# Gate tile in two passes, and the parameter and cache transposes behind the first head tiles

**Profile.** How to read it: one execution, slowest core, us unless ns; L and a number is a source line. 1 busy time by engine, 2 the same in 40 slices (tenths; PEclk the granted TensorE clock), 3 DMA queues, 4 the chain that set the end, 5 groups by cost and what they waited for, 6 DMA issues and landing times.

```text
span 1224.0 us, 19221 instructions
## 1 busy us (share of the span) xinstructions
PE 1194.0 (98%) x7512; PEld 1118.3 (91%) x7512; DVE 858.6 (70%) x1522; ACT 450.7 (37%) x667; POOL 21.7 (2%) x37
## 2 busy tenths in 40 slices
PE   8999999999999999999998999979999999999997
PEld 7998999899999999999998998778988989899896
DVE  5644469887987989897655444976666666667677
ACT  5442243124323422331147223443525336254352
POOL 2000000000000000200000000000000000000000
PEclk9999999999999999999999999989999999999999
DMA  8342362344226213422322126123213231332323
GB/s 233 117 109 77 102 164 70 104 127 110 69 86 192 62 50 108 135 78 70 81 75 67 55 76 234 69 90 100 92 64 121 69 121 36 120 121 70 103 78 147
DMA packets 147834, 123.97 MB, mean 101 GB/s; under 512 B 13615, under 2 KB 131591, under 8 KB 147762
## 3 DMA queue, kind: packets, MB, share of 16 engines
q1 hardware_dynamic: 125138, 99.03, 27.4%
q10 hardware_dynamic: 22624, 23.95, 5.9%
HBM read 106.13 MB, written 16.83 MB: 100 GB/s over the span
## 4 chain that ended last, share of the span: by engine, by line
PE 84%; DVE 9%; ACT 3%; issue 2%; DMA 1%; SPq 0%; DVEq 0%; ACTq 0%; POOLq 0%; POOL 0%
PE out L417 40%; PE out L2317 15%; PE bank L2356 9%; PE out L2356 6%; PE bank L2004 5%; DVE CV L1254 4%; PE bank L1999 3%; PE out L2267 2%; PE bank L2267 2%; DVE WK L1254 2%; DVE WK L1251 1%; DVE WL L346 1%; DMA WK<-in_x_prompt 1%; PE out L398 1%; ACT CV L733 1%
## 5 line engine op out<-in xcount | busy, mean ns | idle before, releaser
L417 PE MATMUL out<-XH,WH 128*128 128x320 f32 (+1 forms) x1024 | 239.6, 315 | 0.0
L417 PE MATMUL out<-XH,WL 128*128 128x320 f32 (+1 forms) x1024 | 237.4, 313 | 0.0
L417 PE MATMUL out<-XL,WH 128*128 128x320 f32 (+1 forms) x1024 | 237.1, 313 | 0.0
L1254 DVE SCALAR_TENSOR_TENSOR CV<-WK,cwu,CV 128x512 f32<-128x512 f32 x480 | 226.5, 543 | 0.0
L417 PEld LDWEIGHTS out<-XH,WH 128*128 128x128 f32 x1024 | 171.3, 189 | 5.0 <-issue 4.8
L417 PEld LDWEIGHTS out<-XL,WH 128*128 128x128 f32 x1024 | 172.4, 188 | 1.8 <-issue 1.3
L417 PEld LDWEIGHTS out<-XH,WL 128*128 128x128 f32 x1024 | 172.0, 188 | 1.5 <-issue 1.3
L346 DVE TENSOR_TENSOR WL<-ST,WH 128x1024 fp32r<-128x1024 f32 x85 | 104.5, 1230 | 83.7 <-ACT WH L338 82.5
L338 ACT ACTIVATE WH<-ST 128x1024 fp32r<-128x1024 f32 x85 | 89.6, 1055 | 114.8 <-PE out L417 58.9
L767 ACT ACTIVATE WK<-out 128x640 f32<-128x640 f32 (+1 forms) x56 | 39.8, 710 | 202.1 <-PE out L417 200.6
L1251 DVE TENSOR_TENSOR WK<-out,WK 128x512 f32<-128x512 f32 (+3 forms) x82 | 44.8, 567 | 59.7 <-PE out L417 39.9
(11 more groups left out here) (252 smaller groups left out, 2137.6 us busy)
## 6 DMA issues: line engine op xcount, KB each, us to landing
ST<-in_w_in SPq DMA_DIRECT2D x65, 512.0 KB, 4.1
ST<-in_w_ff SPq DMA_DIRECT2D x32, 1024.0 KB, 5.2
WK<-in_state_mlstm_C ACTq DMA_DIRECT2D x32, 256.0 KB, 3.8
o_C_sample<-WK ACTq DMA_DIRECT2D x32, 256.0 KB, 2.7
WK<-in_x_prompt SPq DMA_DIRECT2D x8, 512.0 KB, 7.2
ST<-in_w_branch_m SPq DMA_DIRECT2D x8, 512.0 KB, 4.2
ST<-in_w_branch_c SPq DMA_DIRECT2D x8, 512.0 KB, 4.1
ST<-in_w_out SPq DMA_DIRECT2D x8, 512.0 KB, 3.6
```

The source lines that it names most:

```text
L417: last = pe.matmul(out[s][:, h, 0:H], w[:, s, kk, :], x[:, kk, h * H:(h + 1) * H], start=(m < 2), stop=(m >= len(ms) - 2))
L1254: return dve.scalar_tensor_tensor(o, x, s, y, op0, op1)
```

**Old kernel.**

| what | value |
|---|---|
| median of 3 runs | 1223.79 us |
| span of the profiled execution | 1224.0 us |
| TensorE busy, share of the span | 1194.0 us, 98% |
| VectorE busy | 858.6 us, 70% |
| ScalarE busy | 450.7 us, 37% |
| share of the chain that ended last, TensorE | 84% |
| 20 to 30 us: TensorE busy, granted clock | 9.44 us, 1.00 |
| 30 to 35 us: TensorE busy, granted clock | 3.56 us, 0.76 |
| 35 to 40 us: TensorE busy, granted clock | 5.00 us, 0.90 |
| 40 to 45 us: TensorE busy, granted clock | 5.00 us, 1.00 |

**Reference program.**

```python
hin = rmsnorm(x, g_pre_mix)
z = hin @ w_in                                   # (656 frames x 1024) @ (1024 x N_IN)
it = z[..., OFF_I:OFF_F] + bif[:M_HEADS]          # 4 input gates
lf = log_sigmoid(z[..., OFF_F:OFF_CA] + bif[M_HEADS:])   # 4 forget gates
k = heads(z[..., OFF_K:OFF_V]) * DH ** -0.5       # head tiles: 128 columns each
padded = concatenate([conv_buf, u], axis=1)       # conv_buf is the cache of 30 frames
cv = depthwise_conv_valid(padded, conv_w, conv_b)
```

**Change tried.** The gate tile loads only its 8 columns. Their high and low parts lie side by side in one stationary matrix of 128 columns (8 high, 8 low, the rest zeroed once), so a pass gives both products, and two passes (XH, XL) take the place of three. Its result has 16 rows; the four-row groups of the low part are moved by two more small transfers and added to the high ones by VectorE, which adds the product of low weights and low activations too. The loads of head tiles 1 and 2 are issued ahead of the vectors and the cache. The transposes of the parameters and of the first half of the cache stand behind the first head tile, those of the second half behind the second; their copies on ScalarE move into the head's order of work.

```diff
--- before.py
+++ after.py
@@ -205,7 +205,7 @@
     gpf = x2q
     mis = sb("mis", [P, 16])
     pmask, wsp, ghd = mis[:, 0:2], mis[:, 2:4], mis[:, 4:6]
-    mhalf, bif, onesd = mis[:, 6:12], mis[0:2 * HEADS, 12:13], mis[:, 13:14]
+    mhalf, bif, onesd = mis[:, 6:12], mis[0:4 * HEADS, 12:13], mis[:, 13:14]
     gpb = CVF[:, P + 3 * D + DH:P + 4 * D + DH]
     VEC = ["g_pre_mix", "g_headnorm", "conv_b", "ln_g", "ln_b", "g_post_mix", "g_pre_ffn", "g_post_ffn"]
 
@@ -230,11 +230,13 @@
             o = rb + min(i, 2) * T
             return WK[0:HEADS, o:o + T]
         o = (2, 3, 4, 5, 6).index(i) * T
-        return CVF[0:HEADS, o:o + T]
-
-    GI8 = WK[0:2 * HEADS, rb:rb + T]
+        return GLR[0:HEADS, o:o + T]
+
+    GI16 = WK[0:4 * HEADS, rb:rb + T]
     r9 = rb + 3 * T
-    assert 5 * T <= 6 * T2
+    assert 5 * T <= 5 * D
+    NG = 2 * HEADS
+    wg_raw, wg_hi, wg_lo = ST[:, 0, :, 0:NG], WH[:, 0, :, 0:NG], WH[:, 0, :, NG:2 * NG]
     m0r = WK[0:HEADS, r9:r9 + NB + NPC + 1]
     wlr = WK[0:HEADS, r9 + 16:r9 + 29]
     wld = WK[0:HEADS, r9 + 32:r9 + 84].rearrange("p (h j) -> p h j", h=HEADS)
@@ -387,16 +389,14 @@
         s, H = n.par % 2, half(n)
         for h, ready in ((0, 4), (1, 6)):
             pe.wait_ge(sem("xh"), ready)
-            for i, (w, x) in enumerate(((WH, XH), (WL, XH), (WH, XL))):
+            for i, x in enumerate((XH, XL)):
                 if i == 0:
-                    pe.wait_ge(sem("w_hi"), val(n) + 1)
-                elif i == 1:
                     pe.wait_ge(sem("w_lo"), val(n) + 1)
                 else:
                     pe.wait_ge(sem("xl"), ready)
                 for kk in range(KT):
-                    last = pe.matmul(out[s][:, h, 0:H], w[:, s, kk, :], x[:, kk, h * H:(h + 1) * H],
-                                     start=(i == kk == 0), stop=(i == 2 and kk == KT - 1))
+                    last = pe.matmul(out[s][:, h, 0:H], WH[:, s, kk, :], x[:, kk, h * H:(h + 1) * H],
+                                     start=(i == kk == 0), stop=(i == 1 and kk == KT - 1))
         last.then_inc(sem("tile_done"), 1)
 
     def gemm(pe, n, xh, xl, gaps=(), rhs_ready=None):
@@ -557,9 +557,12 @@
             frames(xtok0, "xin", FIRST[:2])
             dma(gpb, a["g_pre_mix"].to_broadcast([P, D]), "gpb")
             frames(xtok0, "xin", FIRST[2:])
-            load_tile(sp, N(0), w_in, 0, OFF_I)
-            dma(bif[:, :], a["b_if"].rearrange("o h -> h o"), "smalls", True)
+            dma(wg_raw, w_in[:, 0:KT, OFF_I:OFF_I + NG], "ld0", True)
+            sp.wait_ge(sem("v_consts"), 1)
+            dma(bif[0:NG, :], a["b_if"].rearrange("o h -> h o"), "smalls", True)
             dma(m0r[:, 0:NB], a["state_mlstm_m"].rearrange("o b h -> (o h) b"), "smalls", True)
+            for r in range(2):
+                load_tile(sp, N(N_HEADS0 + r), w_in, 0, OFF_K + r * P)
             for i, nm in enumerate(VEC):
                 dma(CVF[KT * i:KT * i + KT, 0:P], a[nm].rearrange("o (k p) -> (o k) p", p=P), "vecs")
             dma(CVF[0:CONV_W, P:P + D], a["conv_w"][0], "vecs")
@@ -574,6 +577,8 @@
                 cols = [o + x * P for o in (OFF_K, OFF_Q, OFF_V, OFF_O) for x in range(2)]
                 cols += [o + x * P for x in range(2) for o in (OFF_CB, OFF_CA)]
                 for r, col in enumerate(cols):
+                    if r < 2 and first:
+                        continue
                     if r == 7 and first:
                         sp.wait_ge(sem("cache_out"), 16)
                         sp.wait_ge(sem("rows_out"), 32)
@@ -752,14 +757,17 @@
 
             for j in range(3):
                 x_hi(j)
-            hi(N(0))
+            act.wait_ge(sem("ld0"), 16)
+            copy(wg_hi, wg_raw, "w_hi")
             for j in range(3, 6):
                 x_hi(j)
             hi(N(1))
-            act.wait_ge(sem("t_par"), 1)
-            copy(prm[:, :], B6[:, 0:64], "prm_ready")
-            copy(n0t[:, :, :], B6[:, 64:128].rearrange("p (j b) -> p j b", j=2), "prm_ready")
-            copy(cwt[:, :, :], B7[:, 0:KT * CONV_W].rearrange("p (k w) -> p k w", k=KT), "prm_ready")
+
+            def params():
+                act.wait_ge(sem("t_par"), 1)
+                copy(prm[:, :], B6[:, 0:64], "prm_ready")
+                copy(n0t[:, :, :], B6[:, 64:128].rearrange("p (j b) -> p j b", j=2), "prm_ready")
+                copy(cwt[:, :, :], B7[:, 0:KT * CONV_W].rearrange("p (k w) -> p k w", k=KT), "prm_ready")
 
             def evac(n, o, fn=ACT.Copy, **kw):
 
@@ -777,13 +785,15 @@
 
             act.wait_ge(sem("smalls"), 32)
             act.wait_ge(sem("tile_done"), 1)
-            act.activation(two(GI8), gout(N(0))[0:2 * HEADS], ACT.Identity, bias=bif[:, 0:1]).then_inc(sem("of0"), 1)
+            act.activation(two(GI16), gout(N(0))[0:2 * NG], ACT.Identity, bias=bif[:, 0:1]).then_inc(sem("of0"), 1)
             act.wait_ge(sem("of0"), 1)
-            act.dma_start(row(1), WK[HEADS:2 * HEADS, rb:rb + T]).then_inc(sem("f_rows"), 16)
-            cache_copies(0)
-            cache_copies(4)
-            act.wait_ge(sem("cache_sb"), KT)
-            act.dma_start(d_cache, xc).then_inc(sem("cache_out"), 16)
+            for to, j in ((1, 1), (4, 2), (5, 3)):
+                act.dma_start(row(to), WK[j * HEADS:(j + 1) * HEADS, rb:rb + T]).then_inc(sem("f_rows"), 16)
+
+            def cache_store():
+                act.wait_ge(sem("cache_sb"), KT)
+                act.dma_start(d_cache, xc).then_inc(sem("cache_out"), 16)
+
             def rows_log():
                 act.wait_ge(sem("r_nabs"), 1)
                 copy(row(3), row(3), "r_e", ACT.Exp)
@@ -906,9 +916,15 @@
                     epilogue_root(i - 1)
                 evac(n, two(k[:, 0, :]), scale=DH ** -0.5)
                 hi(n + 2)
+                if first:
+                    params()
+                    cache_copies(0)
                 states_in(i)
                 evac(n + 1, two(k[:, 1, :]), scale=DH ** -0.5)
                 hi(n + 3)
+                if first:
+                    cache_copies(4)
+                    cache_store()
                 if not first:
                     exp_weights(i)
                     epilogue_out(i - 1)
@@ -1258,6 +1274,8 @@
             dve.memset(mv[:, :, :], 0.0)
             dve.memset(colA[:, :, :], 0.0)
             dve.memset(onesd[:, :], 1.0)
+            dve.memset(bif[:, :], 0.0)
+            dve.memset(WH[:, 0, :, :].bitcast(F32), 0.0)
             dve.memset(qzo[:, :, :], 0.0).then_inc(sem("qz"), 1)
             V.link(dve.memset(up[:, :, 0:PAD], 0.0))
             dve.memset(ones[:, :], 1.0).then_inc(sem("v_consts"), 1)
@@ -1293,17 +1311,17 @@
             x_scaled(4)
             x_lo(2)
             x_scaled(5)
-            lo(N(0))
+            dve.wait_ge(sem("w_hi"), 1)
+            tt(wg_lo, wg_raw, wg_hi.bitcast(F32), ALU.subtract).then_inc(sem("w_lo"), 1)
             for j in range(3, 6):
                 x_lo(j)
             lo(N(1))
 
-            dve.wait_ge(sem("prm_ready"), 3)
-
             def rows_b():
 
-                dve.wait_ge(sem("t_cache"), KT)
-                dve.wait_ge(sem("f_rows"), 16)
+                dve.wait_ge(sem("f_rows"), 48)
+                V.inc(tt(row(0), row(0), row(4), ALU.add))
+                V.link(tt(row(1), row(1), row(5), ALU.add))
                 V.link(dve.tensor_scalar(row(2), row(1), 0.0, None, ALU.min))
                 stt(row(3), row(2), 2.0, row(1), ALU.mult, ALU.subtract).then_inc(sem("r_nabs"), 1)
                 dve.wait_ge(sem("r_e"), 1)
@@ -1361,6 +1379,7 @@
                    ident[0:HEADS, 0:HEADS].unsqueeze(2).to_broadcast([HEADS, HEADS, 13]), ALU.mult).then_inc(sem("wld"), 1)
 
             def rows_columns():
+                dve.wait_ge(sem("prm_ready"), 3)
                 dve.wait_ge(sem("t_cols"), 1)
                 dve.tensor_copy(colA[0:NMETA, :, 0:3], B4[0:NMETA, 0:12].rearrange("p (x h) -> p h x", h=HEADS)
                                 ).then_inc(sem("cols"), 1)
@@ -2020,13 +2039,15 @@
                        "t_x" if kk == KT - 1 else None)
                 keep_busy(4)
             gemm_first(pe, N(0))
-            pe.wait_ge(sem("vecs"), 16 * (len(VEC) + 2))
-            tr(B6[:, 0:64], CVF[0:64, 0:P])
-            for j in range(2):
-                tr(B6[:, 64 + 32 * j:96 + 32 * j], CVF[0:32, P + D + P * j:P + D + P * j + P])
-            for kk in range(KT):
-                tr(B7[:, CONV_W * kk:CONV_W * kk + CONV_W], CVF[0:CONV_W, P + P * kk:2 * P + P * kk],
-                   "t_par" if kk == KT - 1 else None)
+
+            def params():
+                pe.wait_ge(sem("vecs"), 16 * (len(VEC) + 2))
+                tr(B6[:, 0:64], CVF[0:64, 0:P])
+                for j in range(2):
+                    tr(B6[:, 64 + 32 * j:96 + 32 * j], CVF[0:32, P + D + P * j:P + D + P * j + P])
+                for kk in range(KT):
+                    tr(B7[:, CONV_W * kk:CONV_W * kk + CONV_W], CVF[0:CONV_W, P + P * kk:2 * P + P * kk],
```

(13 more changed lines are left out.)

**Effect.** New time over old: 1.0216, so slower.

The changed kernel takes 1250.57 us (median of 4 runs, 1250.04 to 1251.06), the kernel before 1223.76 us beside it: ratio 1.0216, 95% interval 1.0203 to 1.0229. That is slower by 26.8 us; the forecast was 1226, range 1221 to 1231. The profiled executions have spans of 1249.1 and 1224.0 us, 25.1 us apart. The rest of the 26.8 lies within the scatter: single runs of the kernel before lie between 1221 and 1226 us, and the profiled one is among the longer ones.

What follows compares the result with a forecast made beforehand. The prediction took TensorE to set the kernel's end; 0 us by tile 2, 1 us of cache transposes and 1 us of lower clock made about 2 us lost, carried to the end: 1226 us, range 1221 to 1231.

Steps and rivals of the forecast that it cites:

- The gate tile: Opening, on TensorE: 32 matmuls cost about 4.85 us in place of 7.26 for 48, ending near 26.1 us.
- the 2 us of the opening: Opening: 0 by tile 2's start, 1 us between tiles 2 and 3, 1 us of lower clock, carried to the end.
- the eight microseconds of the forecast: Opening: head tile 1 runs from about 26.1 to 33.3 us instead of starting at 34.19; expected given back before tile 2.
- The wait for the copies: Before head tile 2: TensorE, done at 34.3 us, stands 7 us until ScalarE's cache copies are ready near 41.3 us.
- The moved gate rows: Row chain in the opening: three DMA issues instead of one, with about 2 us for landing.
- The lower clock: After TensorE's long stand in the opening: a lower clock for a while, counted as 1 us more.
- The first cache transposes: Before head tile 2: four, from copies ready near 41.3 us to about 42.4 us, when tile 2 started before.
- the first exponential, 34.2 us: Row chain in the opening: VectorE frees it near 34.2 us, after issues, landing, two added 0.83 us sums, minimum and negation.
- The second half of the cache transposes: Between head tiles 2 and 3 on TensorE: now stands there and costs about 1 us.
- The way to the other side: Opening: rows come before tile 1 ends, copies are not held up, about 4 us stay won, 1220 us; no separate chance.

**Why the prediction was wrong.**

The prediction took the opening for all that the change touches, summed 2 us lost there and carried this to the end. The measured loss is 26.8 us, outside the range (1250.6 us, not 1221 to 1231). In the profile 6.7 us of it are lost in the opening and 19.5 us in the loop over heads 1 to 3, which the prediction did not look at.

**The main cause: where the loop's code stands.** The change drops 16 matmuls and their weight loads from TensorE's code ahead of the loop over heads 1 to 3. Since then each of the two turns back of the loop stalls TensorE twice (3.4 and 2.4 us at the first turn, 3.2 and 3.8 at the second) with nothing to wait for that the profile shows, and what follows runs at a lower clock for a while (granted clock 0.65 from 277 to 285 us, 1.00 before the change). A pass takes 123.6 and 123.9 us in place of 114.04: 19.5 us for two turns. The queue that carries TensorE's instructions has 65 packets in place of 48; from 262 to 491 us, two passes, the old kernel fetched none and the changed one 16, one of them in each stall. With 32 idle instructions put in, so that the loop stood where it had stood, the changed kernel took 1229.7 us and the passes 114.05. With nothing changed but 32 instructions fewer ahead of the loop, the old kernel took 1245.3 us against 1224.1, passes of 123.9 us (and about 2 us in its opening). The step that failed was carrying the 2 us of the opening to the end: the loop, whose code is not edited, was put at nothing without a word, and it cost 19.5 us.

The Trainium skill, "Runtime: NRT & Kernel Launch", section "Instruction fetch mechanics", says that an engine's instruction memory (128 KiB for TensorE) is refilled in blocks of 16 KiB, 256 instructions, and that a taken branch whose target is not in the current two-page window waits for a fetch. The traces agree with the block: 0.79 MB in 48 packets is 16 KB each, and with 224 instructions put in ahead of the loop, 256 past the bad place, the passes of the old kernel took 125.0 and 124.3 us. The same section also calls the memory two lines without a cache's benefit; for TensorE the traces speak against that, as the old kernel ran two passes of 114 us without one packet on that queue.

**The gate tile** was to cost about 4.85 us for 32 matmuls and did (7.26 for 48 before), and head tile 1 was to follow at once, which held too: it started at 26.28 us in place of 34.19, the eight microseconds of the forecast.

**The wait for the copies** was named rightly as what gives the gain back, but the sum, 2 us lost by tile 3, was too small: 6.7 us were lost by tile 5, 4.0 of them by the start of tile 2 (46.14 us against 42.14), where the forecast had none. Three of its terms were mis-sized. The moved gate rows were allowed about 2 us to land, and the last of the three transfers took 5.02 us in the profiled run (3.8 and 4.0 with 32 and 64 idle instructions put in), while the next weight tiles were loading. The lower clock was to cost 1 us; head tile 2 took 9.23 us in place of 7.2, so 2. The first cache transposes were to take 1.1 us and took 1.83 at the low clock (granted 0.50). The time at which VectorE was to free the first exponential, 34.2 us, comes out of the prediction's terms only with 0.6 us for each of the two added issues, which it does not say; at the 1.20 us that it names they give about 35.4. The added issues took 0.6 us, so no error came of it. That the order on ScalarE is the reason for the stand is shown: with the copies moved ahead of the exponentials and logarithm of the gate rows, and the loop's code put back, the kernel took 1221.9 us, 0.19% under the kernel before (interval 0.08 to 0.30%), against 1229.7 without that move.

**The second half of the cache transposes** between tiles 2 and 3 was put at 1 us and took 0.82, as forecast in the main.

**The way to the other side** (rows ready before tile 1 ends, 4 us won) did not come by itself. The run with the copies ahead of the gate rows and the loop put back won 3.3 us in place of 4, not because the rows were ready sooner, but because the copies no longer waited for them.

What stays open: how many blocks TensorE keeps. By an estimate from the program (a split matmul or transpose as 2 instructions, a plain float32 matmul as 4, everything else as 1), the loop has about 1650 instructions, 6.4 blocks, and can touch seven or eight by its place; the trace shows 1579 matmuls and weight loads in a pass of the old kernel, with waits and branches not among them. That seven are kept and eight are not would fit every run here; it was not tested with a loop of another size. Open too is what sets the length of a stand, 2.4 to 4.5 us: the loads of the next pass keep the DMA engines 82% busy from 267 to 277 us, and no run takes them away.

**What to carry to other kernels.**

When an edit changes the number of instructions ahead of a long hardware loop, compare the length of a pass and the count of instruction packets of both kernels before judging the edit: 32 instructions fewer cost this kernel about 20 us, and 32 idle ones put back gave them back. If packets have appeared in later passes, pad ahead of the loop in a stretch where the engine stands anyway. And when work moves behind a tile, look at what its helper engine does first in order: here putting the parameter and cache copies ahead of the gate rows on ScalarE was worth 8 us.

**What the hardware showed that was not expected.**

- TensorE ran two loop passes of 114 us without a packet on its instruction queue, and in another placement of the same code fetched in every pass (48 against 65 packets) and stood 5.8 and 7.0 us at the two turns.
- The placements of the loop that were good and bad, in instructions from its place in the old kernel: -32 bad (two kernels), 0 good (two), +32 good (two), +224 bad (one).
- A transfer of 10 KB within on-chip memory took 3.8 to 5.0 us to land, where about 2 was expected.
- Idle instructions are not free: 32 instructions of satisfied waits at the start moved the first matmul from 3.31 to 5.42 us, and 224 of them moved it to 26.28 us, about 103 ns each. With 32 the time of the kernel did not change (1225.5 against 1225.2 us). Put into the stand of the changed kernel's opening, 64 took no longer than 32 (1229.2 and 1229.7 us).
